# The up projection of a feed-forward block by Strassen's seven products

## The chip, the cores and the metric

The kernel runs on one core of a Trainium2 chip. The metric is the device time of one launch in microseconds (us), median of the runs. A core has five engines that run side by side, each in the order of its own program: TensorE (PE, matmuls, with PEld for the loads of its stationary operand), VectorE (DVE), ScalarE (ACT), GpSimd (POOL) and SyncE (SP, which only issues transfers here). They meet through semaphores. SBUF is the core's memory, PSUM holds the matmuls' sums.

## The reference, cut to what matters

One step of a decoder layer over 2048 prompt tokens and 8 sequences of 4 sample tokens (2080 in all), D_MODEL = 1024, D_FF = 2816, all float32. The change is in the first half of the feed-forward block:

```python
def _conv_ffn(h, prefix, w_up, w_conv, b_conv, w_down):
    up = h @ w_up                                   # [tokens, 1024] @ [1024, 2 * 2816]
    full = jnp.concatenate([prefix.astype(up.dtype), up], axis=1)
    l = up.shape[1]
    conv = b_conv
    for j in range(CONV_W):                         # CONV_W = 3
        conv = conv + full[:, j:j + l] * w_conv[j]
    gate, val = jnp.split(conv, 2, axis=-1)
    y = (jax.nn.gelu(gate) * val) @ w_down
    return y, full[:, -(CONV_W - 1):]
```

`h` is the RMS-normed residual; `prefix` is zero for the prompt. The rest (mixer, output projection, down projection, per-layer embedding) is the same in both kernels.

## The kernel before

`build` calls five phases, one after another: `phase_in`, `phase_mix`, `phase_up`, `phase_down`, `phase_ple`. Each writes one program for every engine; the order of work is written out by hand, there is no planner, and each phase ends with a barrier over the engines (L480, L481).

**Precision.** A float32 product is made of three matmuls in the format float32r: both operands are split into a rounded part (ACT copies) and the rest (DVE subtracts), and `wh*xh + wh*xl + wl*xh` is summed in PSUM. So every weight and every activation passes through ACT and DVE once.

**phase_up.** Features stand on the partitions, tokens in the columns. The tokens are five blocks of TB = 416 columns (NBLK = 5). First 17 tiles of 128 tokens are scaled (DVE, L2122), turned on TensorE (L2156), rounded by ACT (L2055) and split by DVE (L2132) into `xh`, `xl`, which stay in SBUF for the whole phase. Then come 22 values of j, each with two chunks of 128 features, kind 0 (the gate) and kind 1 (the value). A chunk is 5 blocks x 8 pieces of the contraction x 3 matmuls = 120 matmuls (`product`, L2163); in all 44 chunks, 5280 matmuls. The weights of a chunk are loaded by SP once (512 KB), multiplied by the norm's gain on POOL (L1942), rounded by ACT (L1988) and split by DVE (L2078).
Behind each block ACT copies the sums from PSUM to `up` (L2010), and makes the convolution's own tap with scale and bias (L2016). DVE adds the two other taps (`convolve`, L2094), ACT takes the gelu (L2025) and DVE multiplies gate and value (L2101). SP stores the result to `hidden` in DRAM. POOL keeps the last two columns of each feature for the state output (L1949, L1950) and puts the samples' prefix in place (L1957).
The loop runs j = 1 to 21 with one program body per engine (Fori). At its end the kernel before copies one piece from `conv` for phase_down (L1978), which otherwise begins on data prefetched to `lanes`.

## Time and profile before

| | |
|---|---|
| runs, us | 2674.16, 2676.24, 2678.44 |
| median | 2676.24 us |
| profiled execution, span | 2675.9 us |
| phase_up, from its first to its last matmul (L2156 and L2163) | 870.4 to 1887.0 us |
| TensorE's mean granted clock | 0.987 of 2.4 GHz |

The profile comes from one execution. A row's duration runs from an instruction's start to its end, and pipelined instructions overlap, so how fast an engine takes them is read from their starts. "Idle before" is the time for which the engine stood still, with what ended it.

### The profile page before, as it was taken

To read this page: it belongs to the slowest core of one execution; us is meant where nothing else is said; L and a number is where in the kernel's file an instruction comes from. 1 tells how busy PE (TensorE), PEld (TensorE's weight loads), DVE (VectorE), ACT (ScalarE), POOL (GpSimd) and SP (SyncE) were. 2 spreads that over 40 slices of the span, in tenths; PEclk is the share of its full clock that TensorE was granted. 3 is DMA by queue.
4 is the path that set the end of the run, shared out by engine and by line. 5 is a ranking of instruction groups with operands and counts; after the bars stand their busy time and mean duration, and the time that the engine had idled before them with its cause. 6 is when DMAs were issued, how large, how long until landed. Compare 5 with 4: busy or idle time off the path is not lost. (4 is left out here: it accounts for less than half of the span.)

```text
span 2675.9 us, 37166 instructions
## 1 busy us (share of the span) xinstructions
PE 2606.4 (97%) x13774; PEld 2346.5 (88%) x13774; DVE 1040.3 (39%) x1725; ACT 878.8 (33%) x1796; POOL 495.0 (18%) x608
## 2 busy tenths in 40 slices
PE   8999999989998999999999999999899999999998
PEld 6789899878776999999999999999688878887887
DVE  4200000277983644444444444343521243334332
ACT  4311111244553533333333333333412142233322
POOL 1100100144654011111111111111000013231222
PEclk9999999998999999999999999999999999999999
DMA  5211222463344311111111111112543476653221
GB/s 169 86 63 59 71 67 68 124 167 109 116 128 145 125 51 41 54 41 54 38 57 38 57 35 59 35 52 77 182 120 102 117 242 180 198 153 119 71 88 43
DMA packets 269574, 254.35 MB, mean 95 GB/s; under 512 B 22792, under 2 KB 229356, under 8 KB 269452
## 3 DMA queue, kind: packets, MB, share of 16 engines
...
q8 instruction: 51, 0.84, 0.1%
...
## 5 line engine op out<-in xcount | busy, mean ns | idle before, releaser
L2163 PE MATMUL up_acc<-xh,up_wh 128*128 128x416 f32 x1760 | 620.1, 352 | 0.0
L2163 PE MATMUL up_acc<-xl,up_wh 128*128 128x416 f32 x1760 | 617.1, 351 | 0.0
L2163 PE MATMUL up_acc<-xh,up_wl 128*128 128x416 f32 x1760 | 616.7, 350 | 0.0
L2094 DVE SCALAR_TENSOR_TENSOR up_conv<-up_up,ffn_features,up_conv 128x416 f32<-128x416 f32 (+1 forms) x440 | 284.0, 645 | 570.1 <-ACT up_conv L2016 557.9
L2163 PEld LDWEIGHTS up_acc<-xh,up_wl 128*128 128x128 f32 x1760 | 330.6, 188 | 4.0
L2163 PEld LDWEIGHTS up_acc<-xl,up_wh 128*128 128x128 f32 x1760 | 331.1, 188 | 2.7
L2163 PEld LDWEIGHTS up_acc<-xh,up_wh 128*128 128x128 f32 x1760 | 330.2, 188 | 2.7
L2010 ACT ACTIVATE up_up<-up_acc 128x416 f32<-128x416 f32 (+1 forms) x220 | 113.0, 514 | 606.5 <-PE up_acc L2163 606.5
L2696 PE MATMUL down_acc<-ple_wh,ple_sh 128*128 128x512 f32 x704 | 276.1, 392 | 15.1 <-DVE ple_wl L2518 11.0
L2696 PE MATMUL down_acc<-ple_wh,ple_sl 128*128 128x512 f32 x704 | 275.2, 391 | 0.0
L2696 PE MATMUL down_acc<-ple_wl,ple_sh 128*128 128x512 f32 x704 | 275.2, 391 | 0.0
L1949 POOL COPY tail<-up_up 128x2 f32 (+1 forms) x44 | 22.8, 517 | 816.2 <-ACT up_conv L2016 816.2
L2696 PEld LDWEIGHTS down_acc<-ple_wh,ple_sh 128*128 128x128 f32 x704 | 132.9, 189 | 44.5 <-DVE ple_sl L2534 9.3
L2528 DVE TENSOR_TENSOR ple_sl<-lanes,ple_sh 128x2816 fp32r<-128x2816 f32 x31 | 102.2, 3296 | 177.8 <-ACT ple_sh L2428 177.8
L2696 PEld LDWEIGHTS down_acc<-ple_wh,ple_sl 128*128 128x128 f32 x704 | 132.8, 189 | 27.7
L2696 PEld LDWEIGHTS down_acc<-ple_wl,ple_sh 128*128 128x128 f32 x704 | 133.0, 189 | 27.4
L339 ACT ACTIVATE in_outs<-in_acc 128x416 f32<-128x416 f32 (+3 forms) x86 | 47.1, 548 | 328.5 <-PE in_acc L461 180.0
L2016 ACT ACTIVATE up_conv<-up_acc,ffn_features 128x416 f32<-128x416 f32 x220 | 154.8, 704 | 0.0
L280 DVE TENSOR_TENSOR in_wl<-in_raw,in_wh 128x1024 fp32r<-128x1024 f32 x16 | 25.5, 1606 | 312.4 <-ACT in_wh L332 312.4
L461 PE MATMUL in_acc<-in_xh,in_wh 128*128 128x416 f32 x384 | 135.1, 352 | 0.0
L461 PE MATMUL in_acc<-in_xl,in_wh 128*128 128x416 f32 x384 | 134.6, 350 | 0.0
L461 PE MATMUL in_acc<-in_xh,in_wl 128*128 128x416 f32 x384 | 134.3, 350 | 0.0
...
## 6 DMA issues: line engine op xcount, KB each, us to landing
...
hidden<-up_conv SPq DMA_DIRECT2D x110, 208.0 KB, 1.9
...
```

The lines of the kernel that those rows point to most:

```text
L280: nc.vector.tensor_tensor(wl[:, slot[n]], raw(n)[:, :, :], wh[:, slot[n]].bitcast(F32), ALU.subtract).then_inc(ready, 1)
L339: nc.scalar.activation(out[bank][rows, 0:width], acc[rows, 0:width], func)\
L461: last = nc.tensor.matmul(acc[bank][:, 0:TB], w[:, s, k, :], x[:, k, b * TB:(b + 1) * TB], start=(k == 0 and p == 0), stop=(k == KC - 1 an ...
L1949: nc.gpsimd.tensor_copy(tail[:, at, 0:2].rearrange("p a c -> p (a c)"), up[NBLK - 1][:, LAST:LAST + 2])
L2010: nc.scalar.activation(up[b][:, 2:2 + prompt], a[:, 0:prompt], ACT.Copy)
L2016: nc.scalar.activation(conv[b][:, :], a[:, 0:TB], ACT.Identity, scale=taps[:, at, 2:3].rearrange("p a c -> p (a c)"), bias=bias[:, at]).th ...
L2094: last = nc.vector.scalar_tensor_tensor(out=out, in0=x(c), in1=out, scalar=taps[:, at, c:c + 1].rearrange("p a c -> p (a c)"), op0=ALU.mul ...
L2163: last = nc.tensor.matmul(acc[b][:, 0:TB], w[kind][:, k, :], x[:, k, b * TB:(b + 1) * TB], start=(k == 0 and p == 0), stop=(k == KC - 1 an ...
L2528: nc.vector.tensor_tensor(sl[s][:, :, :], raw[s][:, :, :], sh[s][:, :, :].bitcast(F32), ALU.subtract).then_inc(split, 1)
L2696: last = nc.tensor.matmul(acc[s][:, :], x[s][:, k, :], ww[:, k, :], start=(k == 0 and p == 0), stop=(k == FC - 1 and p == 2))
```

## The change

It replaces all of `phase_up`. The up projection is one product of weights (1024 x 5632) and tokens (1024 x 2080). It is now cut into 2 x 2 blocks: the contraction into two halves of 512 (K1, K2), the 256 features of a j into gate and value (128 each), the tokens into a left and a right half. Eight block products of the plain scheme become seven, on sums of blocks (the Winograd form of Strassen's algorithm, called units 1 to 7 in the code). The four results are made from the seven by sums: some in PSUM, where a second unit is added to the first, the others by DVE out of PSUM and SBUF.

The tokens are taken in three passes (PASSES) of 696, 696 and 688 columns, in halves of 348, 348 and 344 (HALF). A step g (0 to 65) is one j of one pass. Its seven units have 4 pieces of the contraction x 3 matmuls each, of 348 or 344 columns: 84 matmuls. PE's order in a step is 1, 5, 4 of the step before, 6, 2, 3, 7. Weights are loaded, rounded and split anew in each pass (132 loads of 512 KB where there were 44), into a ring of 8 units (`ah`, `al`, RING); the norm's gain is put on the tokens when they come out of PSUM (`lay`), not on the weights.

Per step, POOL makes four sums of weight blocks, 128 x 512 each (`first_sums`, `later_sums`), and the product of gate and value, which DVE made before. ACT rounds seven 128 x 512 pieces, copies four results of 348 columns out of PSUM, makes two own taps and the gelu on 696 columns. DVE splits the seven pieces, adds three results out of PSUM (`gates_left`, `gates_right`, `values_right`) and makes the four other taps on 696 columns. Per pass, POOL makes four sums of token blocks (128 x 1392 each), ACT rounds seven token blocks and DVE splits them. In the last pass the samples' columns add four 32-wide taps to a step on DVE and six small copies on POOL, and a tap waits for `saved`, which POOL gives after `save(g, kind)`. Everything is unrolled. phase_mix no longer prepares the first weights; phase_down's first data come from one transfer.

The diff's core, with repeated parts left out:

```diff
-        self.raw, self.wh, self.wl = [], [], []
-        for kind in range(2):
-            self.raw.append(sb(f"raw{kind}", [P, KC, P]))
-            self.wh.append(sb(f"wh{kind}", [P, KC, P], F32R))
-            self.wl.append(sb(f"wl{kind}", [P, KC, P], F32R))
+        self.raw = [[sb(f"raw{i}{kind}", [P, KC, P]) for kind in range(2)] for i in range(2)]
+        self.sums = sb("sums", [P, 4, 4, P])
...
-                if t == NT + 2:
-                    pool.wait_ge(up.raw_in[0], 16)
-                    nc.gpsimd.tensor_tensor(up.raw[0][:, :, :], up.raw[0][:, :, :], bcast(up_gain, P), ALU.mult)\
-                        .then_inc(up.gained, 1)
...
+UNITS = 7
+PASSES = 3
+HALF = [348, 348, 344]
+FROM = [0, 2 * 348, 4 * 348]
+STEPS = PASSES * FC
+RING = 8
...
+        def piece(m, g):
+            gates, values = raw[g % 2]
+            return {1: gates[:, 0:4, :], 2: gates[:, 4:8, :], 4: values[:, 4:8, :], 5: sums[:, 0], 6: sums[:, 1],
+                    3: sums[:, 2], 7: sums[:, 3]}[m]
+        def token_block(m, p):
+            return {1: turned_x[0][:, :, left(p)], 2: turned_x[1][:, :, left(p)], 3: turned_x[1][:, :, right(p)],
+                    4: turned_x[1][:, :, left(p)], 5: turned_x[0][:, :, right(p)], 6: t2[:, :, left(p)],
+                    7: t3[:, :, left(p)]}[m]
...
+            def load_w(g, kind):
+                if g >= 2:
+                    sp.wait_ge(weight_sums, 4 * (g - 2) + 4)
+                    sp.wait_ge(a_ready, unit_at(g - 2, (2, 4)[kind]) + 1)
+                sp.dma_start(raw[g % 2][kind][:, :, :], w_view[:, :, kind * FF + g % FC * P:kind * FF + (g % FC + 1) * P])\
+                    .then_inc(raw_in[g % 2][kind], 16)
...
+            for g in range(STEPS):
+                if g + 2 < STEPS:
+                    load_w(g + 2, 0)
+                    load_w(g + 2, 1)
...
+                if g >= 1:
+                    store(g - 1)
...
+            def weight_sum(g, n, m, out, a, b, op):
+                if g >= 1:
+                    pool.wait_ge(a_ready, unit_at(g - 1, m) + 1)
+                nc.gpsimd.tensor_tensor(out, a, b, op).then_inc(weight_sums, 1)
+            def first_sums(g):
+                gates, values = raw[g % 2]
+                for kind in range(2):
+                    pool.wait_ge(raw_in[g % 2][kind], 16 * (g // 2 + 1))
+                weight_sum(g, 1, 5, sums[:, 0], values[:, 0:4, :], values[:, 4:8, :], ALU.add)
+                pool.wait_ge(weight_sums, 4 * g + 1)
+                weight_sum(g, 2, 6, sums[:, 1], sums[:, 0], gates[:, 0:4, :], ALU.subtract)
+            def later_sums(g):
+                gates, values = raw[g % 2]
+                pool.wait_ge(weight_sums, 4 * g + 2)
+                weight_sum(g, 3, 3, sums[:, 2], gates[:, 4:8, :], sums[:, 1], ALU.subtract)
+                weight_sum(g, 4, 7, sums[:, 3], gates[:, 0:4, :], values[:, 0:4, :], ALU.subtract)
...
+            def right_sums(p):
+                k1, k2 = turned_x
+                for h in range(2):
+                    pool.wait_ge(laid[h], tiles_to(p))
+                pool.wait_ge(scaled, tiles_to(p))
+                nc.gpsimd.tensor_tensor(t3[:, :, left(p)], k2[:, :, right(p)], k1[:, :, right(p)], ALU.subtract)\
+                    .then_inc(token_sums, 1)
...
+                nc.gpsimd.tensor_tensor(k1[:, :, right(p)], k1[:, :, right(p)], k1[:, :, left(p)], ALU.subtract)\
+                    .then_inc(token_sums, 1)
+                pool.wait_ge(token_sums, 4 * p + 2)
+                nc.gpsimd.tensor_tensor(t2[:, :, left(p)], k2[:, :, right(p)], k1[:, :, right(p)], ALU.subtract)\
+                    .then_inc(token_sums, 1)
+            def left_sum(p):
+                pool.wait_ge(b_ready, block_at(p, 2) + 1)
+                pool.wait_ge(token_sums, 4 * p + 3)
+                nc.gpsimd.tensor_tensor(turned_x[1][:, :, left(p)], turned_x[1][:, :, left(p)], t2[:, :, left(p)],
+                                        ALU.subtract).then_inc(token_sums, 1)
...
+            def save(g, kind):
+                p, f, here = pass_of(g), g % FC + kind * FC, up[g % 2][kind]
+                pool.wait_ge((gate_right, val_right)[kind], g + 1)
+                if g >= FC:
+                    pool.wait_ge(prefixed[kind], prefixes(g))
+                n = prompts(p)
+                copy = nc.gpsimd.tensor_copy(tail[:, f, 0:2], here[:, n:n + 2])
+                if p == PASSES - 1:
+                    own = here[:, 2 + n:2 + n + TS].rearrange("p (q c) -> p q c", c=SL)
+                    nc.gpsimd.tensor_copy(tail[:, f, 2:18].rearrange("p (q c) -> p q c", c=2), own[:, :, SL - 2:SL])
+                    if g > 2 * FC:
+                        pool.wait_ge(convolved[kind], g)
+                    nc.gpsimd.tensor_copy(up_s[kind][:, :, 2:2 + SL], own)
+                    copy = nc.gpsimd.tensor_copy(up_s[kind][:, :, 0:2], prefix[:, f, :].rearrange("p (q c) -> p q c", c=2))
+                copy.then_inc(saved[kind], 1)
...
+                nc.gpsimd.tensor_tensor(conv[g % 2][1][:, 0:n], conv[g % 2][1][:, 0:n], conv[g % 2][0][:, 0:n], ALU.mult)\
+                    .then_inc(made, 1)
...
+            for g in range(STEPS):
+                p, j = pass_of(g), g % FC
+                set_prefix(g)
...
+                if j == 0 and p > 0:
+                    left_sum(p)
+                if g >= 1:
+                    save(g - 1, 1)
+                    product(g - 1)
+                if g + 2 < STEPS:
+                    first_sums(g + 2)
+                save(g, 0)
+                if g + 2 < STEPS:
+                    later_sums(g + 2)
+                if j == FC - 3 and p + 1 < PASSES:
+                    right_sums(p + 1)
...
+            for g in range(STEPS):
+                ahead_of = split_steps(g)
+                p, opens, ends = pass_of(g), g % FC == 0 and g > 0, g % FC == FC - 1 and g + 1 < STEPS
...
+                keep_one(g)
...
+                round_weights(*ahead_of[0])
+                if g + 1 < STEPS:
+                    round_weights(*ahead_of[1])
+                if g > 0:
+                    keep_five(g)
+                    gelu(g - 1)
+                    values_left(g - 1)
...
+                if g > 0:
+                    own_tap(g - 1, 1)
...
+            def split_weights(g, m):
+                q = unit_at(g, m)
+                dve.wait_ge(a_high, q + 1)
+                nc.vector.tensor_tensor(al[:, q % RING], piece(m, g), ah[:, q % RING].bitcast(F32), ALU.subtract)\
+                    .then_inc(a_ready, 1)
...
+                nc.vector.tensor_tensor(here, cross[:, 0:n], here, ALU.add).then_inc(gate_right, 1)
...
+            def tap(g, kind, c):
+                p, f = pass_of(g), g % FC + kind * FC
+                n = prompts(p)
+                if c == 1:
+                    dve.wait_ge(tapped[kind], g + 1)
+                    dve.wait_ge(prefixed[kind], prefixes(g))
+                    if p == PASSES - 1:
+                        dve.wait_ge(saved[kind], g + 1)
...
+            for g in range(STEPS):
+                ahead_of = split_steps(g)
+                p, opens, ends = pass_of(g), g % FC == 0 and g > 0, g % FC == FC - 1 and g + 1 < STEPS
+                if g > 0:
+                    values_right(g - 1)
+                    tap(g - 1, 0, 1)
...
+                split_weights(*ahead_of[0])
+                if g > 0:
+                    tap(g - 1, 0, 0)
...
+                if g + 1 < STEPS:
+                    split_weights(*ahead_of[1])
...
+                if g > 0:
+                    tap(g - 1, 1, 1)
+                if g + 1 < STEPS:
+                    split_weights(*ahead_of[2])
+                if g > 0:
+                    tap(g - 1, 1, 0)
+                i = tile_at(g)
+                if i is not None:
+                    lay(i)
...
+                if g + 1 < STEPS:
+                    split_weights(*ahead_of[3])
+                gates_left(g)
+                if g + 1 < STEPS:
+                    split_weights(*ahead_of[4])
...
+                if g + 1 < STEPS:
+                    split_weights(*ahead_of[5])
+                gates_right(g)
+                if g + 1 < STEPS:
+                    split_weights(*ahead_of[6])
+                if ends:
+                    split_block(p + 1, 3)
...
+            def unit(g, m, acc, opens, closes):
+                p, q = pass_of(g), unit_at(g, m)
+                if g % FC == 0:
+                    pe.wait_ge(b_ready, block_at(p, m) + 1)
+                pe.wait_ge(a_ready, q + 1)
+                for k in range(4):
+                    for i, (a, b) in enumerate(((ah, bh), (ah, bl), (al, bh))):
+                        last = nc.tensor.matmul(acc[:, 0:HALF[p]], a[:, q % RING, k, :], b[:, m - 1, k, left(p)],
+                                                start=(opens and k == 0 and i == 0), stop=(k == 3 and i == 2),
+                                                skip_group_check=True)
+                last.then_inc(done, 1)
...
+            def four(g):
+                pe.wait_ge(val_right, g + 1)
+                unit(g, 4, chain[g % 2], False, True)
+            def five(g):
+                if g >= 1:
+                    pe.wait_ge(gate_right, g)
+                unit(g, 5, cross, True, False)
...
+                one(g)
+                five(g)
+                four(g - 1)
+                six(g)
+                two(g)
+                three(g)
+                seven(g)
+            four(STEPS - 1)
```

On GpSimd a turn of the loop before (one gate chunk; `up4` is the last block's result) reads:

```order
L1949 COPY tail<-up_up4 128x2
L1950 ISA
L1950 COPY tail<-up_up_s 128x16
L1956 ISA
L1957 ISA
L1957 COPY up_up_s<-ffn_features 128x8x2
L1941 ISA
L1942 TENSOR_TENSOR up_raw0<-up_raw0,gains 128x1024
```

There are two such turns in a j, one large operation each. In the change, one whole step of the second pass stands there instead (`raw00` and `raw01` are gate and value weights, `conv1x` the step before):

```order
L2081 COPY up_up00<-tail 128x2
L2081 COPY up_up01<-tail 128x2
L2091 COPY tail<-up_up11 128x2
L2107 TENSOR_TENSOR up_conv11<-up_conv11,up_conv10 128x696
L2032 TENSOR_TENSOR up_sums<-up_raw01 128x512
L2032 TENSOR_TENSOR up_sums<-up_sums,up_raw00 128x512
L2091 COPY tail<-up_up00 128x2
L2032 TENSOR_TENSOR up_sums<-up_raw00,up_sums 128x512
L2032 TENSOR_TENSOR up_sums<-up_raw00,up_raw01 128x512
```

The large operations of three steps' span have gone from two to fifteen, and each reads two SBUF operands. On VectorE a stretch of the loop before reads (taps, and the split of a weight chunk):

```order
L2094 SCALAR_TENSOR_TENSOR up_conv0<-up_up0,ffn_features,up_conv0 128x416 x2
L2078 TENSOR_TENSOR up_wl1<-up_raw1,up_wh1 128x1024
L2094 SCALAR_TENSOR_TENSOR up_conv1<-up_up1,ffn_features,up_conv1 128x416 x2
L2094 SCALAR_TENSOR_TENSOR up_conv2<-up_up2,ffn_features,up_conv2 128x416 x2
```

In the change, from the first gate result added out of PSUM to the last tap of the value (`up10`, `up11` are gate and value of one step):

```order
L2344 TENSOR_TENSOR up_up10<-up_second,up_up10 128x348
L2307 TENSOR_TENSOR up_al<-up_raw00,up_ah 128x512
L2307 TENSOR_TENSOR up_al<-up_sums,up_ah 128x512
L2351 TENSOR_TENSOR up_up10<-up_cross,up_up10 128x348
L2307 TENSOR_TENSOR up_al<-up_sums,up_ah 128x512
L2358 TENSOR_TENSOR up_up11<-up_chain1,up_up11 128x348
L2371 SCALAR_TENSOR_TENSOR up_conv10<-up_up10,ffn_features,up_conv10 128x696
L2307 TENSOR_TENSOR up_al<-up_raw10,up_ah 128x512
L2371 SCALAR_TENSOR_TENSOR up_conv10<-up_up10,ffn_features,up_conv10 128x696
L2307 TENSOR_TENSOR up_al<-up_sums,up_ah 128x512
L2371 SCALAR_TENSOR_TENSOR up_conv11<-up_up11,ffn_features,up_conv11 128x696
L2307 TENSOR_TENSOR up_al<-up_raw01,up_ah 128x512
```

The weights' splits now stand between all other operations, one every second row. `up_second`, `up_cross` and `up_chain` lie in PSUM, all other operands in SBUF.

## Rows read from the trace of the kernel before
**Rows 1.** Page of the profile, part 1: TensorE's busy time, share of the span, instructions.
```profile
PE 2606.4 (97%) x13774; PEld 2346.5 (88%) x13774; DVE 1040.3 (39%) x1725; ACT 878.8 (33%) x1796; POOL 495.0 (18%) x608
```
**Rows 2.** Busy time by stretch: length, engines' busy us (instructions), granted clock, DMA share, GB/s.
```profile
870.00:881.00 11.00, 7.69 (x49) 6.73 (x49) 8.52 (x14) 5.83 (x11) 2.10 (x3) 0.80 0.75 248
881.00:918.00 37.00, 37.00 (x236) 35.98 (x234) 29.23 (x49) 22.95 (x48) 2.89 (x6) 1.00 0.42 130
918.00:1886.60 968.60, 968.60 (x5136) 959.47 (x5135) 402.23 (x663) 338.69 (x790) 121.37 (x169) 1.00 0.15 49
1886.60:1900.00 13.40, 4.37 (x12) 3.19 (x11) 7.84 (x14) 7.72 (x15) 0.65 (x2) 0.68 0.32 103
```
**Rows 3.** Groups by shape, TensorE: tiles, shapes, count, busy us, mean ns, idle before.
```profile
L2163 PE MATMUL up_acc<-xh,up_wh 128*128 128x416 f32 x1760 | 620.1, 352 | 0.0
```
**Rows 4.** Timeline of TensorE in phase_mix, 256-column matmuls: start us, duration us.
```profile
814.71 0.28 PE L948 MATMUL mix_o_acc<-mix_square_h,mc_average 128*128 128x256 f32 x1
814.83 0.28 PE L948 MATMUL mix_o_acc<-mix_square_l,mc_average 128*128 128x256 f32 x1
814.95 0.28 PE L948 MATMUL mix_o_acc<-mix_square_h,mc_average 128*128 128x256 f32 x1
```
**Rows 5.** Chain that ended last: start us, duration us; 24 matmuls of 512 columns.
```profile
2431.72 5.45 PE ple_gate_acc L2924 x24
```
**Rows 6.** Groups by shape, VectorE.
```profile
L2094 DVE SCALAR_TENSOR_TENSOR up_conv<-up_up,ffn_features,up_conv 128x416 f32<-128x416 f32 x352 | 229.5, 652 | 442.5 <-ACT up_conv L2016 431.8 <-DVE up_conv L2094 0.2
...
L2518 DVE TENSOR_TENSOR ple_wl<-up_x_area,ple_wh 128x512 fp32r<-128x512 f32 x40 | 25.8, 688 | 5.2 <-ACT ple_wh L2418 5.1
...
L2094 DVE SCALAR_TENSOR_TENSOR up_conv<-up_up_s,ffn_features,up_conv 128x32 f32<-128x32 f32 x88 | 21.6, 246 | 0.0
```
**Rows 7.** Timeline of VectorE, phase_up's opening: two 512-wide operations that read PSUM.
```profile
873.15 1.28 DVE L2132 TENSOR_TENSOR xl<-up_turn,xh 128x512 fp32r<-128x512 f32 x2
```
**Rows 8.** Groups by shape, ScalarE.
```profile
L2016 ACT ACTIVATE up_conv<-up_acc,ffn_features 128x416 f32<-128x416 f32 x220 | 154.8, 704 | 0.0
...
L2428 ACT ACTIVATE ple_sh<-lanes 128x2816 fp32r<-128x2816 f32 x31 | 79.2, 2554 | 17.2 <-DMA lanes<-hidden 17.2
L2025 ACT ACTIVATE up_gates<-up_conv 128x416 f32<-128x416 f32 x110 | 61.2, 560 | 27.3 <-DVE up_conv L2094 27.3
...
L2418 ACT ACTIVATE ple_wh<-up_x_area 128x512 fp32r<-128x512 f32 x40 | 23.7, 626 | 10.5 <-DMA up_x_area<-in_w_down 9.9
```
**Rows 9.** One line's instructions, GpSimd, 512 wide: duration ns min/median/max, first and last start.
```profile
L1371 POOL TENSOR_TENSOR mix_square_l<-mix_square,mix_square_h x16: 1264/1277/2844, 535.8 to 829.4; 128x512 fp32r<-128x512 f32 x16
```
**Rows 10.** The same for GpSimd's line of 1024 columns.
```profile
L1362 POOL TENSOR_TENSOR mix_y<-mix_y,mix_res x17: 2327/2348/2441, 588.3 to 865.9; 128x1024 f32<-128x1024 f32 x16, 32x1024 f32<-32x1024 f32 x1
```
**Rows 11.** Timeline of GpSimd around four operations of phase_down.
```profile
2224.06 5.12 POOL L2644 TENSOR_TENSOR rows_area<-rows_area,down_area 128x1024 f32<-128x1024 f32 x1 [1.69 <-DVE rows_area L2601]
...
2239.20 2.42 POOL L2644 TENSOR_TENSOR rows_area<-rows_area,down_area 128x1024 f32<-128x1024 f32 x1 [1.70 <-DVE rows_area L2601]
```
**Rows 12.** Timeline of VectorE in the same stretch.
```profile
2223.82 3.08 DVE L2528 TENSOR_TENSOR ple_sl<-lanes,ple_sh 128x2816 fp32r<-128x2816 f32 x1
...
2240.23 4.33 DVE L2528 TENSOR_TENSOR ple_sl<-lanes,ple_sh 128x2816 fp32r<-128x2816 f32 x1 [1.18 <-ACT ple_sh L2428]
```
**Rows 13.** Timeline of GpSimd in phase_mix.
```profile
705.00 1.28 POOL L1371 TENSOR_TENSOR mix_square_l<-mix_square,mix_square_h 128x512 fp32r<-128x512 f32 x1
```
**Rows 14.** Timeline of VectorE in phase_mix, same moment; its inputs are PSUM and SBUF.
```profile
704.99 1.41 DVE L1607 SCALAR_TENSOR_TENSOR mix_y<-mix_out_acc,mix_rstd,mix_gain_rows 128x512 f32<-128x512 f32 x2 [1.30 <-POOL mix_rstd L80]
```
**Rows 15.** Timeline of GpSimd in phase_up's loop: a small copy.
```profile
1324.11 0.20 POOL L1957 COPY up_up_s<-ffn_features 128x16 f32 x1 [0.94 <-DVE up_conv L2094]
```
**Rows 16.** One tile's instructions (up_raw): its transfers, issue to landing.
```profile
DMA to landing us min/median/max: 3.7/3.9/8.8
```
**Rows 17.** Timeline of TensorE, phase_up begins.
```profile
870.40 2.79 PE L2156 MATMUL up_turn<-ident,up_gates 128*128 128x128 f32 x12 [8.28 <-PEq L481]
```
**Rows 18.** Timeline of ScalarE, phase_down begins.
```profile
1893.44 0.84 ACT L2504 ACTIVATE ple_sh<-lanes 128x768 fp32r<-128x768 f32 x1 [5.24 <-PEq L481]
```

648 lines of the change are left out of this document (381 added, 267 removed).

## The prediction
> **What bounds the kernel now.** First the page's busy times, to see who has no slack: TensorE is busy for 2606.4 of 2675.9 us, VectorE for 39% [rows 1]. Then the stretches, to see where phase_up lies: 870.3 to about 887 us before phase_down, and between 918.0 and 1886.6 TensorE has no gap at all, with the clock at 1.00 of 2.4 GHz, while VectorE works 402 and GpSimd 121 of 968.6 us [rows 2]; the groups of the matmuls show 0.0 idle before them [rows 3]. So phase_up is bound by TensorE's matmuls, 5136 instructions in 968.6 us, 188.6 ns each at 416 columns [rows 2]. The other engines wait for it and have more than half their time free.
>
> **What a narrower matmul costs.** The change trades 5280 matmuls of 416 columns for 66 x 84 = 5544 of 348 or 344. Their pace lies between two rows: 256 columns start every 0.12 us, each with its own load of 128 x 128 [rows 4], 416 every 0.1886 [rows 2]. On the line between them 348 columns take 0.159 and 344 take 0.158 us. (The group of 512 columns, 24 in 5.45 us, is 0.227 [rows 5] and lies near the same line: no floor by the weight loads is near.) A step of 84 matmuls would be 13.4 us, in the last pass 13.25. Over the whole phase that is 5544 x 0.159 = 880 against 5280 x 0.1886 = 996 us: TensorE alone would win 116 us.
>
> The Trainium skill, page TensorE: Matmul & The Clock Gate, section Back-to-back issue gap, gives N/2.4 + 2.5 ns for a warm matmul, 147.5 ns at 348 columns. For 416 columns it gives 175.8, where the rows have 188.6 [rows 2]; by the page a step of matmuls would be 12.4 us. The sum below does not use it.
>
> **What the other engines have to do in 13.4 us.** This is the part that decides. Durations, from slopes between rows:
> - VectorE. A split of 128 x 512 is 0.69 [rows 6], and starts 0.6 after the one before (two 512-wide operations take 1.28 together [rows 7]). A tap over 696 columns: 0.652 at 416 and 0.246 at 32 [rows 6] give 1.06 ns a column, so 0.95, and 0.86 from start to start. A sum of 348 columns out of PSUM is about 0.43 from start to start. A step: 7 x 0.6 + 4 x 0.86 + 3 x 0.43 = 8.9 us.
> - GpSimd. 128 x 512 with two inputs takes 1.26 [rows 9], 1024 columns 2.33 [rows 10]: 2.08 ns a column, so the product of 696 takes 1.65. A small copy 0.2 [rows 15]. A step: 4 x 1.26 + 1.65 + 3 or 4 copies = 7.4 us; in the last pass four or six copies more, 8.2.
> - ScalarE, at 0.84 ns a column (2816 and 512 columns): 7 x 0.63 for the rounding, 4 copies of 348 x 0.50, two own taps of 0.70 + 280 columns = 0.94, gelu 0.56 + 280 columns = 0.80 [rows 8]: 9.1 us.
>
> Each alone fits into 13.4 us. But **VectorE and GpSimd do not run at once.** Where GpSimd's 1024-column operation begins 0.24 us after a VectorE operation with two SBUF inputs, it takes 5.12 us and ends 2.28 us after the other; where it begins first, it takes 2.42 and the VectorE operation takes 4.33 in place of 3.08 [rows 11, 12]. Each waits until the other is through, less about 0.13 us. Where VectorE reads one of its inputs from PSUM, both run at their own pace (1.28 us on GpSimd [rows 13], and 1.41 for two on VectorE [rows 14]). In the kernel before GpSimd has so little to do in phase_up that this costs nothing. In the change the 7 splits and the 4 taps, all with two SBUF inputs, and GpSimd's 5 large operations and copies must share one step: 7 x 0.6 + 4 x 0.86 = 7.6, and 4 x 1.13 + 1.52 + 0.6 = 6.7, together 14.3 us, over TensorE's 13.4.
>
> On this the Trainium skill has two rules that differ. Advanced Engine Details and Errata, section Mode Summary, names only VectorE instructions in a 2-port mode as those that block GpSimd; by that the splits and taps would pass freely and the time would be that of the first rival. GPSIMD Engine Reference, section Key points, adds those with two SBUF inputs; the pairs above bear this one out [rows 11, 12].
>
> **The walk through a step.** The port is not the whole story, since the order is fixed. I follow passes 0 and 1 from T, the end of the value's last tap of step g-1 on VectorE. Split to 0.6; then the product, released at T, holds the port to 2.1 (the PSUM sum gates_left hides in it); two splits to 3.3. The value weights of step g+2, whose load is issued when the split before that tap is done (T - 0.9) and lands 3.9 us later [rows 16], are there at 3.1: weight sum 5 runs to 4.45 (gates_right hides), split to 5.05, weight sum 6 to 6.2 (values_right hides), tap to 7.1, split to 7.7, sum 3 to 8.9, tap to 9.8. Now ScalarE: gelu, values_left, one rounding, the own tap, 2.5 us, to 12.4; sum 7, a split and the copies fit in here. Tap, split, tap: 14.8 us, and the next T. TensorE waits in this: `five` of step g+1 waits for gates_right. So **14.8 us a step**. Bounds: 13.4 (TensorE, if the sums slip into ScalarE's 2.5 us) and 15.6 (0.05 us more at each of some 16 handovers).
>
> In pass 2 the gate's first tap of step g also waits for `saved`: GpSimd's four copies behind weight sum 6, behind the load. GpSimd goes on with sum 3 before VectorE gets the port, the taps are 1.1 us with their 32-wide part, and the same walk gives 17.4 us (16 to 18.6).
>
> **The other parts.**
> - Opening. Today the first turn starts at 870.4 after 8.28 us of barrier [rows 17], the first product at 881.0. In the change unit 1 can start at about 880, but unit 5 needs two sums of token blocks (1392 columns, 3.1 us each by the slope) after the sixth tile is laid at 16 us, a rounding and a split; then units 6, 3 and 7 wait in a row for blocks, left_sum and the first results. By the same walk step 0's seven units end some 44 us after 870.3, at 914 (910 to 918).
> - 13 token tiles within passes 0 and 1: 0.7 us each on VectorE, 9 us.
> - Two changes of pass: 7 block splits of 1392 columns (1.5 us each, 10.5) and 4 token sums (2.9 each with the port, 11.7), 22 us in the same port, of which a little hides: 20 each (14 to 25).
> - The last two steps have no weight sums: 13.5 each. The last `four`: 2.
> - End. Today from the last matmul to phase_down's first rounding 6.5 us pass [rows 2, 18]. Then in the change: values_left, own tap, two taps, the product on GpSimd, a store, where five small blocks shrank this before: 3 us more.
> - Nothing: phase_mix's missing split of the first weights hides behind its last matmuls. Three times the weight traffic is 1.35 MB in 14.8 us, 91 GB/s, where another stretch shows 248 [rows 2].
>
> **The sum**, in the profiled execution: 914 + 43 x 14.8 (636) + 9 + 2 x 20 + 20 x 17.4 (348) + 27 + 2 = 1976 us for the last matmul, where it is 1887 now; with the end +92. Span 2675.9 and median 2676.24 are the same to 0.02%, so the forecast is 2768 us. The break-even is a mean step of 14.1 us (1887 - 3 - 914 - 9 - 40 - 2 = 919 over 65 steps); TensorE's 13.4 is under it, the port's 14.8 and 17.4 over it. With all low bounds (14.0, 16, 14, 910) it is 2700, with all high ones 2845.
>
> **Rivals.**
> 1. *The port costs little and TensorE stays the bound.* For it: every engine alone has room. 914 - 2 + 43 x 13.4 + 13 x 1.1 for turns + 2 x 10 + 22 x 13.25 + 2 = 1816, with the end 2608 us, 68 faster. Against it the pairs [rows 11, 12], which are exact. 8%.
> 2. *Only the last pass is late.* The sums find their gaps in passes 0 and 1, and `saved` still makes 15.2 to 16 us steps: 1816 + 20 x 2 to 2.7, 2648 to 2665 us. 7%.
> 3. *In between*, steps of 13.8 and 16.3: 2672 to 2700. 7%.
> 4. *Slower still, by the clock.* In pass 2 TensorE would stand for 4 us of each 17.4; at phase_up's start the granted clock is 0.80 after a standstill of 8.28 [rows 2, 17]. At 1.2 GHz 344 columns take 0.287 us, 84 of them 24 us: over the port's 17.4. If TensorE falls to it in pass 2, +20 x 6.7, 2900 us. It decides from the point where the clock stays low through a whole step; the gaps of my walk are under 3 us each, the row's was 8.28. 5%.
>
> That the change does not do what it says is excluded: the counted program has 5544 matmuls of 348 and 344 columns.
>
> **How the numbers follow.** The forecast, the port and the fixed order as the bound, 2700 to 2845: 73%. Leaving out the first two rivals (15%) below and the last (5%) above gives 2672 to 2845 for 8 in 10. Within 0.2% (2671 to 2681; what a measurement of this kernel can't tell from no change): 2%. Faster: 15%. Slower: 83%.
>
> **What would show it.** In the profile after: phase_up's matmuls at 0.158 to 0.16 us from start to start within a unit; `five` waiting for VectorE's L2351 in nearly every step; L2307 and L2371 with means well over 0.69 and 0.95, L2032 over 1.26, since waiting for the port counts in their durations; steps of 14.8 us between 920 and 1600 and of 17 after. If TensorE shows next to no idle time before L2476, the port was over-rated. If the steps are 13.4 in passes 0 and 1 and long in pass 2, rival 2. If the clock column falls under 0.9 in pass 2, rival 4.

## The result, and the profile after

| | before | after |
|---|---|---|
| median of the runs, us | 2676.18 | 2828.05 |
| range of the runs, us | 2674.16 to 2678.44 | 2818.48 to 2828.40 |
| profiled execution, span, us | 2675.9 | 2826.7 |
| last matmul of phase_up starts, us | 1886.6 | 2032.8 |

The change makes the kernel slower by 5.6%: the ratio is 1.0559, 95% interval 1.0543 to 1.0575. The prediction was 2768 us in a range of 2672 to 2845. The direction and the range hold; of the loss of 152 us it foresaw 92.

First the engines' shares on the page, the line that answers to [rows 1]:

```profile
PE 2566.1 (91%) x14054; PEld 2292.3 (81%) x14054; DVE 1549.9 (55%) x2063; ACT 1072.2 (38%) x1969; POOL 1089.0 (39%) x1128
```

TensorE is busy for 40 us less and the span is 151 us longer; GpSimd's busy time has more than doubled. Then the busy time by stretch, answering to [rows 2]: steps 1 to 13 (pass 0, six of them with a token tile), steps 14 to 19 (pass 0, no tile), steps 45 to 64 (last pass). The columns are length, the engines' busy us with instructions, granted clock, DMA share and GB/s.

```profile
908.67:1139.07 230.40, 193.72 (x1141) 190.32 (x1141) 179.28 (x199) 110.26 (x207) 117.93 (x94) 0.93 0.30 95
1139.07:1225.62 86.55, 82.08 (x507) 80.16 (x506) 80.22 (x85) 45.87 (x84) 58.14 (x42) 1.00 0.31 92
1677.87:2013.51 335.64, 283.24 (x1683) 274.01 (x1682) 264.61 (x362) 153.20 (x281) 221.95 (x300) 0.96 0.30 89
```

A step runs from the first matmul of its unit 1 to that of the next; each boundary above is such a start. So six plain steps take 86.55 us, **14.42 a step**; the last pass takes 335.64 / 20 = **16.78 a step**; but the first stretch takes 17.72. Its single steps are 14.0 to 15.5 us where there is no tile and 20.4 to 21.8 where there is one. In the plain stretch VectorE is busy for 80.22 of 86.55 us.

The groups of the page (busy us, mean ns of one | idle before, releaser), answering to [rows 3, 6, 9]:

```profile
L2371 DVE SCALAR_TENSOR_TENSOR up_conv<-up_up,ffn_features,up_conv 128x696 f32<-128x696 f32 (+1 forms) x264 | 324.0, 1227 | 144.6 <-ACT up_conv L2219 112.2
L2476 PE MATMUL up_cross<-up_bh,up_ah 128*128 128x348 f32 (+1 forms) x528 | 183.5, 348 | 93.4 <-DVE up_up L2351 82.9
L2307 DVE TENSOR_TENSOR up_al<-up_sums,up_ah 128x512 fp32r<-128x512 f32 x264 | 267.5, 1014 | 0.0
L2107 POOL TENSOR_TENSOR up_conv<-up_conv 128x696 f32<-128x696 f32 (+1 forms) x66 | 133.7, 2026 | 345.1 <-DVE up_conv L2371 245.5
L2032 POOL TENSOR_TENSOR up_sums<-up_raw 128x512 f32<-128x512 f32 x132 | 218.6, 1656 | 81.7 <-DVE up_al L2307 71.3
```

A split of 128 x 512 takes 1014 ns in the mean where 688 was the price [rows 6], a sum on GpSimd 1656 where 1277 was [rows 9]. TensorE stands 82.9 us for `gates_right` (L2351) ahead of `five`, in 45 of the 66 steps.

Last, one step with a tile. The timeline of VectorE (start us, duration us, idle before and releaser):

```profile
1082.22 1.70 DVE L2307 TENSOR_TENSOR up_al<-up_sums,up_ah 128x512 fp32r<-128x512 f32 x1
1083.85 1.75 DVE L2323 TENSOR_SCALAR up_gates<-up_x_area,up_rstd 128x1024 f32<-128x1024 f32 x1
1085.52 0.51 DVE L2358 TENSOR_TENSOR up_up<-up_chain,up_up 128x348 f32<-128x348 f32 x1
1085.95 1.67 DVE L2371 SCALAR_TENSOR_TENSOR up_conv<-up_up,ffn_features,up_conv 128x696 f32<-128x696 f32 x1
1091.90 0.69 DVE L2307 TENSOR_TENSOR up_al<-up_raw,up_ah 128x512 fp32r<-128x512 f32 x1 [4.29 <-ACT up_ah L2153]
```

TensorE in the same step, without its products:

```profile
1085.65 1.97 PE L2465 MATMUL up_turn<-ident,up_gates 128*128 128x128 f32 x8 [6.08 <-DVE up_gates L2323]
```

The first three matmuls of unit 1, right behind the transposes:

```profile
1087.27 0.64 PE L2476 MATMUL up_chain<-up_bh,up_ah 128*128 128x348 f32 x1
1087.70 0.49 PE L2476 MATMUL up_chain<-up_bl,up_ah 128*128 128x348 f32 x1
1088.00 0.49 PE L2476 MATMUL up_chain<-up_bh,up_al 128*128 128x348 f32 x1
```

And ScalarE's first operation behind unit 1:

```profile
1090.89 0.46 ACT L2188 ACTIVATE up_up<-up_chain 128x348 f32<-128x348 f32 x1 [7.54 <-PE up_chain L2476]
```

TensorE has ended unit 7 and stands for 6.08 us until VectorE, with the last operation of its loop, has scaled the tile (L2323); only then come the eight transposes and unit 1. Unit 1 starts at 1087.27, and ScalarE copies its result from 1090.89 on, 3.6 us later, where a unit at the full clock takes 1.9: from 1087.27 to 1090.30 the granted clock is 0.50, the 1.2 GHz level, and the matmuls start 0.29 us apart instead of 0.16. (In the 26 steps 1 to 13 and 24 to 36, among which all 13 tiles fall, 118 of some 2184 matmuls start 0.2 to 0.4 us behind the one before; over the pace they add 14.9 us, 1.1 a tile. The granted clock of steps 1 to 13 as a whole is 0.93.) ScalarE rounds the next weights behind that copy, so VectorE then stands for 4.29 us. The delay goes once around all three engines, and the steps between two such ones, 14.0 to 15.5 us, win next to nothing of it back.

The scaling itself shows that one tensor in SBUF as input, beside a column of factors, can be enough for a wait: it begins 0.4 us behind the start of a sum on GpSimd and takes 1.75 us. In number 4 below, where GpSimd makes no sums, the same operation has a median of 0.75 us.

### The profile page after: what moved, and what is told of

It reads as the page before. It is cut to its first block and busy times, and to the rows that moved or that the text cites. A ratio compares the mean times of both kernels' runs of the same rounds, so it can differ in the third digit from the quotient of the medians.

```text
span 2826.7 us, 38265 instructions
## 1 busy us (share of the span) xinstructions
PE 2566.1 (91%) x14054; PEld 2292.3 (81%) x14054; DVE 1549.9 (55%) x2063; ACT 1072.2 (38%) x1969; POOL 1089.0 (39%) x1128
## 5 line engine op out<-in xcount | busy, mean ns | idle before, releaser
L2371 DVE SCALAR_TENSOR_TENSOR up_conv<-up_up,ffn_features,up_conv 128x696 f32<-128x696 f32 (+1 forms) x264 | 324.0, 1227 | 144.6 <-ACT up_conv L2219 112.2
L2476 PE MATMUL up_chain<-up_bh,up_ah 128*128 128x348 f32 (+1 forms) x1056 | 354.6, 336 | 26.5 <-ACT up_up L2202 19.1
L2476 PE MATMUL up_chain<-up_bl,up_ah 128*128 128x348 f32 (+1 forms) x1056 | 349.8, 331 | 0.0
L2476 PE MATMUL up_chain<-up_bh,up_al 128*128 128x348 f32 (+1 forms) x1056 | 348.4, 330 | 0.0
L3036 PE MATMUL down_acc<-ple_wh,ple_sh 128*128 128x512 f32 x704 | 276.1, 392 | 17.9 <-DVE ple_wl L2858 14.5
L2476 PE MATMUL up_cross<-up_bh,up_ah 128*128 128x348 f32 (+1 forms) x528 | 183.5, 348 | 93.4 <-DVE up_up L2351 82.9
L2307 DVE TENSOR_TENSOR up_al<-up_sums,up_ah 128x512 fp32r<-128x512 f32 x264 | 267.5, 1014 | 0.0
L2107 POOL TENSOR_TENSOR up_conv<-up_conv 128x696 f32<-128x696 f32 (+1 forms) x66 | 133.7, 2026 | 345.1 <-DVE up_conv L2371 245.5
L2032 POOL TENSOR_TENSOR up_sums<-up_raw 128x512 f32<-128x512 f32 x132 | 218.6, 1656 | 81.7 <-DVE up_al L2307 71.3
L2307 DVE TENSOR_TENSOR up_al<-up_raw,up_ah 128x512 fp32r<-128x512 f32 x198 | 211.1, 1066 | 54.1 <-ACT up_ah L2153 54.1
L2476 PEld LDWEIGHTS up_chain<-up_bh,up_ah 128*128 128x128 f32 x1056 | 209.6, 198 | 33.7 <-ACT up_up L2202 23.3
L2476 PEld LDWEIGHTS up_chain<-up_bl,up_ah 128*128 128x128 f32 x1056 | 208.7, 198 | 0.0
L2476 PEld LDWEIGHTS up_chain<-up_bh,up_al 128*128 128x128 f32 x1056 | 207.8, 197 | 0.0
```

Of the source, the lines that this page charges most:

```text
L2032: nc.gpsimd.tensor_tensor(out, a, b, op).then_inc(weight_sums, 1)
L2107: nc.gpsimd.tensor_tensor(conv[g % 2][1][:, 0:n], conv[g % 2][1][:, 0:n], conv[g % 2][0][:, 0:n], ALU.mult)\
L2307: nc.vector.tensor_tensor(al[:, q % RING], piece(m, g), ah[:, q % RING].bitcast(F32), ALU.subtract)\
L2371: last = nc.vector.scalar_tensor_tensor(out=out[:, 0:n], in0=up[g % 2][kind][:, c:c + n], in1=out[:, 0:n], scalar=taps[:, f, c:c + 1], op0 ...
L2476: last = nc.tensor.matmul(acc[:, 0:HALF[p]], a[:, q % RING, k, :], b[:, m - 1, k, left(p)], start=(opens and k == 0 and i == 0), stop=(k = ...
L3036: last = nc.tensor.matmul(acc[s][:, :], x[s][:, k, :], ww[:, k, :], start=(k == 0 and p == 0), stop=(k == FC - 1 and p == 2))
```

## The experiments

In all tables the ratio is to the kernel before, run beside it. "Plain" is the mean of steps 14 to 19, "tile" what one of the 13 tiles costs over plain steps (steps 1 to 13 and 24 to 36, less 26 plain ones, over 13), "last" the mean of steps 45 to 64. All three are read from the one profiled execution. Plain steps follow directly on a pass's tiles, so the first of them still hold what the tiles left behind; where that changes a reading, the text gives steps 17 to 19 as well.

| | us | ratio, 95% interval | plain | tile | last |
|---|---|---|---|---|---|
| the change | 2828.05 | 1.0559 (1.0543 to 1.0575) | 14.42 | 6.9 | 16.78 |
| 1 turn behind unit 6 | 2775.01 | 1.0360 (1.0342 to 1.0378) | 14.55 | 2.4 | 16.72 |
| 2 small sums | 2647.84 | 0.9897 (0.9881 to 0.9914) | 13.40 | 3.0 | 13.19 |
| 3 small and idle sums | 2721.87 | 1.0178 (1.0161 to 1.0195) | 13.40 | 2.9 | 16.61 |
| 4 sums, product on VectorE | 2664.84 | 0.9961 (0.9950 to 0.9972) | 13.40 | 4.2 | 13.21 |
| 5 both: 1 and 4 | 2629.03 | 0.9825 (0.9811 to 0.9839) | 13.40 | 1.0 | 13.21 |
| 6 token sums on VectorE too | 2615.03 | 0.9778 (0.9765 to 0.9792) | 13.52 | 0.8 | 13.17 |
| 7 copies saved first | 2825.02 | 1.0551 (1.0534 to 1.0568) | 14.19 | 7.5 | 16.77 |
| 8 product on VectorE | 2794.84 | 1.0441 (1.0425 to 1.0458) | 13.80 | 6.6 | 16.59 |
| 9 both: 7 and 8 | 2788.77 | 1.0421 (1.0405 to 1.0437) | 13.93 | 6.2 | 16.44 |
| 10 and later sums in the stand | 2752.90 | 1.0277 (1.0253 to 1.0301) | 13.48 | 5.7 | 15.77 |
| 11 later sums in the stand, alone | 2796.96 | 1.0453 (1.0426 to 1.0479) | 13.55 | 7.3 | 16.00 |

### 1. Where the tile is turned

```diff
-                i = tile_at(g)
-                if i is not None:
-                    turns(i)
                 one(g)
                 five(g)
                 four(g - 1)
                 six(g)
+                i = tile_at(g)
+                if i is not None:
+                    turns(i)
```

> The changed kernel with one edit: TensorE turns the token tile of a step behind unit 6 of that step, not ahead of unit 1. Theory A (TensorE stands at the step's head until VectorE, which puts the scaling at the very end of its loop, has scaled the tile; the 13 such steps take 20.9 us where the others take 14.6): the steps with a tile fall to about 16.4 us (14.6 and 1.1 for eight transposes, 0.7 on VectorE), 13 x 4.5 = 58 us less, about 2770 us; the granted clock in passes 0 and 1 returns to 1.00. Rival B (the tile costs by its work on VectorE and in the port, wherever the turn stands): steps with a tile stay over 19 us, 2810 us or more.

53 us less, where 58 were expected: 4.1 us for each of the 13 tiles. The granted clock of steps 1 to 13 goes from 0.93 to 0.99:

```profile
912.71:1118.91 206.20, 185.63 (x1140) 180.44 (x1141) 185.93 (x197) 107.04 (x207) 123.63 (x93) 0.99 0.34 104
```

The 2.4 us of the table are too low, since step 14, a "plain" one, takes 17.1 us here by the tile before it and lifts the mean. Counted over steps 1 to 14 and 24 to 38, against the change's own plain 14.42, a tile costs 3.0 us, and 6.9 in the change. So about 4 of the 6.9 us were TensorE standing for an operation at the end of VectorE's loop, with what follows from it; theory A holds. The 3 us that stay fall to 1.0 in number 5, without GpSimd's sums.

### 2 and 3. Is it GpSimd's work, or the wait for its result?

```diff
-                nc.gpsimd.tensor_tensor(out, a, b, op).then_inc(weight_sums, 1)
+                w = P if g < 1 else 4
+                nc.gpsimd.tensor_tensor(out[:, :, 0:w], a[:, :, 0:w], b[:, :, 0:w], op).then_inc(weight_sums, 1)
```

> The changed kernel with GpSimd's four sums of weight blocks cut to 4 of 128 columns of each piece from step 1 on (124 of 128 are left out); every wait and every other instruction stays. Theory P (the port that VectorE and GpSimd share, 14.3 us of work in it, sets the step): the port's work falls to 9.7 us, under TensorE's 13.4, so steps fall from 14.6 to 13.5 us in passes 0 and 1 and from 16.8 to 13.5 to 14.5 in the last pass; 29 us and 46 to 66 us less, with some from the steps with a tile: about 2725 us (2700 to 2745). Rival O (the fixed order of hand-overs between ACT, VectorE and TensorE sets it, not the port): 14.3 us or more and 16 or more, 2805 us or more.

The second of the pair adds idle work behind each small sum:

```diff
+                if 40 <= g < 62:
+                    pool.wait_ge(turned, 2 * len(tiles))
+                    if g > 40 or n > 1:
+                        pool.wait_ge(idle_sums, 4 * (g - 40) + n - 1)
+                    nc.gpsimd.tensor_tensor(xn[0][:, 0:512].rearrange("p (f c) -> p f c", c=16), prefix[:, 0:32, :],
+                                            prefix[:, 12:44, :], op).then_inc(idle_sums, 1)
```

> As the kernel with small sums, but for the sums of steps 40 to 61 GpSimd also makes one operation of 128 x 512 behind each small one, from constants into a spare buffer: full work in the port, and nobody waits for it, except GpSimd's own later operations. Theory P (the port's load): steps 39 to 42 go back to about 14.6 us and steps 46 to 59 to about 16.8 or more, so 45 to 60 us over the small sums in all. Rival L (what the small sums gave was that the rounding of the sums no longer waits for GpSimd's result): steps stay as with the small sums, within 10 us in all.

Numbers 2 and 3 leave out 124 of the 128 columns of every sum from step 1 on, so they do not compute the block; they only show what the sums cost. Small sums gave 180 us, more than the 103 that theory P had put down and outside its range: the tiles (6.9 to 3.0 each) and the changes of pass gained too, and the last pass went down to 13.19 us, which is TensorE alone. Busy time by stretch, steps 14 to 19 and 45 to 64 of the small sums:

```profile
1101.60:1181.99 80.39, 80.39 (x505) 80.39 (x505) 62.12 (x86) 49.81 (x84) 26.25 (x43) 1.00 0.36 104
1573.26:1837.03 263.77, 263.74 (x1682) 263.47 (x1681) 214.31 (x362) 164.99 (x280) 141.41 (x301) 1.00 0.38 112
```

Steps 45 to 64 with the idle operations:

```profile
1577.89:1910.01 332.12, 281.67 (x1683) 272.52 (x1681) 263.01 (x365) 155.25 (x281) 220.43 (x365) 0.97 0.30 90
```

TensorE is busy for 80.39 of 80.39 us in plain steps of the small sums. With the idle operations, whose results nobody reads, steps 46 to 60 are 17.1 to 17.8 us long, and the three without them (62 to 64) 13.17. 74 us of the 180 are lost again, more than the 45 to 60 of theory P, and VectorE, with the same 362 to 365 instructions, is busy for 263.01 us instead of 214.31. It is GpSimd's work itself, not the wait for its sums: theory P holds, L falls. (One wait did come back with it: VectorE's for GpSimd's copies, 27.7 us in these 20 steps beside 4.2 with the small sums. Number 7 shows what removing that wait is worth.) Steps 38 to 42 say less: 13.40 three times, then 13.83 and 14.43, as VectorE first uses up its lead.

### 4 to 6. Taking the work off GpSimd

```diff
+                if 2 <= g + 1 < STEPS:
+                    other_sums(g + 1)
...
+                if g > 0:
+                    product(g - 1)
...
+                if g + 2 < STEPS:
+                    first_sum(g + 2)
```

In VectorE's loop the sums for units 6, 3 and 7 stand ahead of the value's first tap, the product behind the split for unit 6, the sum for unit 5 at the end; GpSimd makes none of them any more from step 2 on.

> The changed kernel with the four weight sums and the product of gate and value moved from GpSimd to VectorE: one sum behind the last split of the loop, three where VectorE waits for ScalarE's own tap, the product behind the split for unit 6. Same result as the changed kernel. VectorE has 4 x 0.6 + 0.75 us more, 12.0 us of work a step; GpSimd only its small copies. Theory P (GpSimd's two-input operations in the port are what costs): steps 13.5 us in passes 0 and 1 and 13.5 to 14.5 in the last, the steps with a tile still long: about 2730 us (2710 to 2755). Rival O (the order of hand-overs on VectorE sets the step, and more work on it makes it longer): 15 us or more, 2830 us or more.

Better than theory P's range of 2710 to 2755, 2664.84 us: both plain and last steps are TensorE's own 13.40 and 13.21. VectorE has five more operations a step and loses nothing by it. Its splits and taps, by shape:

```profile
L2335 DVE TENSOR_TENSOR up_al<-up_sums,up_ah 128x512 fp32r<-128x512 f32 x264 | 181.7, 689 | 0.0
L2399 DVE SCALAR_TENSOR_TENSOR up_conv<-up_up,ffn_features,up_conv 128x696 f32<-128x696 f32 x176 | 176.5, 1003 | 19.9 <-ACT up_conv L2221 19.7
```

The mean split is 689 ns, as in [rows 6], against 1014 in the change. Rival O, that more work on VectorE lengthens the step, falls.

> Both edits together: the sums and the product on VectorE, and the tile turned behind unit 6. With the sums on VectorE a step with a tile still costs 4.2 us over the plain 13.40. Theory A (most of it is TensorE standing for the scaled tile): with the turn behind unit 6 it costs 1.1 for the transposes and little more, 13 x 3 to 3.5 less: about 2622 us (2612 to 2632), 2% under the kernel before. Rival B (VectorE's 1.8 us for a tile on top of 12.0 of 13.4 us cannot be hidden): half of it stays, 2640 us or more.

With the turn behind unit 6 as well, 2629.03 us, 1.75% under the kernel before (0.9825). A tile costs 1.0 us, where 4.2 stood: A holds. What is left over TensorE's steps is the opening and the changes of pass. There the port shows at its plainest. VectorE's timeline in step 20:

```profile
1174.30 3.60 DVE L2399 SCALAR_TENSOR_TENSOR up_conv<-up_up,ffn_features,up_conv 128x696 f32<-128x696 f32 x1
1177.83 3.68 DVE L2335 TENSOR_TENSOR up_al<-up_raw,up_ah 128x512 fp32r<-128x512 f32 x1
1181.43 3.88 DVE L2399 SCALAR_TENSOR_TENSOR up_conv<-up_up,ffn_features,up_conv 128x696 f32<-128x696 f32 x1
1185.23 0.68 DVE L2335 TENSOR_TENSOR up_al<-up_sums,up_ah 128x512 fp32r<-128x512 f32 x1
```

GpSimd's, with the three sums of token blocks:

```profile
1173.97 3.20 POOL L2059 TENSOR_TENSOR up_x_area<-up_turned_x 128x1392 f32<-128x1392 f32 x1
1177.24 3.70 POOL L2062 TENSOR_TENSOR up_turned_x<-up_turned_x 128x1392 f32<-128x1392 f32 x1
1181.03 3.54 POOL L2065 TENSOR_TENSOR up_x_area<-up_turned_x 128x1392 f32<-128x1392 f32 x1
```

A split of 0.68 us takes 3.68 when it is issued 0.6 us after GpSimd has begun: the two engines take turns, one whole operation each.

```diff
-                if j == FC - 3 and p + 1 < PASSES:
-                    right_sums(p + 1)
...
+                if p + 1 < PASSES and FC - 6 <= g % FC <= FC - 4:
+                    right_sum(g % FC - (FC - 6), p + 1)
```

The lines taken out are GpSimd's, three sums in a row; those put in are VectorE's, one a step.

> The kernel with both edits, and in it the three sums of token blocks ahead of a change of pass (128 x 1392 each) moved from GpSimd, which makes them one behind the other in one step, to VectorE, one each in three steps. In the trace of both edits they take 3.2 to 3.7 us each and VectorE's two taps and a split between them 3.6 to 3.9 in place of 0.69 and 0.94; steps 20 and 42 are 18.7 and 19.3 us long in place of 13.4. Theory P: on VectorE they cost 1.5 each, in three steps with 1.4 us of slack: both steps go back to 13.4 to 14, 10 us less, 2619 us (2614 to 2623). Rival O (TensorE waits at the change of pass for the blocks' rounding and splits anyway and only waits there a little longer): within 3 us of both edits' 2629.

14 us less, where 10 were expected: steps 20 and 42, 18.7 and 19.3 us before, are 13.40, and the steps with a sum at most 0.5 us longer. VectorE's timeline has two of the sums so:

```profile
1150.93 1.60 DVE L2339 TENSOR_TENSOR up_turned_x<-up_turned_x 128x1392 f32<-128x1392 f32 x1
1164.83 1.60 DVE L2339 TENSOR_TENSOR up_x_area<-up_turned_x 128x1392 f32<-128x1392 f32 x1
```

At **2615.03 us this version beats both kernels**, the one before by 2.2% (0.9778, 0.9765 to 0.9792). What stays is step 0 (33.6 us) and one step of 25.7 to 25.8 us at each change of pass.

### 7 to 9. Two small edits in the last pass

```diff
+                if p == PASSES - 1:
+                    save(g, 0)
                 if g + 2 < STEPS:
                     first_sums(g + 2)
-                save(g, 0)
+                if p < PASSES - 1:
+                    save(g, 0)
```

> The changed kernel with one edit: in the last pass GpSimd saves the samples' columns of the gate ahead of the sums for units 5 and 6, where it does so behind them. Theory W (the tap's wait for these copies, 32 us in 20 steps in the trace, makes the last pass slower than the others): steps of the last pass fall from 16.8 to 15.3 us, 30 us less, about 2798 us. Rival P (GpSimd's and VectorE's work in the port is what fills the step; the same work in another order takes as long): steps stay over 16.4 us, 2820 us or more.

No difference (1.0551 beside 1.0559). The wait itself is gone. The waits in 1700 to 1900 us (total us, times, longest), first in the change:

```profile
DVE up_conv L2371 <- POOL up_up_s L2099: 19.3, 12, 3.5
```

With the copies saved first:

```profile
DVE up_conv L2374 <- POOL up_up_s L2099: 2.4, 12, 0.5
```

But VectorE is now busy for 292.79 us of the last pass instead of 264.61: the sums that used to run while it waited now lie across its taps. Theory W falls; the wait has come back as longer operations. The stretch of steps 45 to 64:

```profile
1681.44:2016.77 335.33, 283.38 (x1682) 274.23 (x1681) 292.79 (x362) 155.17 (x281) 217.85 (x300) 0.96 0.30 89
```

The second edit moves only the product (L2107) to VectorE, behind its split for unit 6, as in number 4.

> The changed kernel with only the product of gate and value moved from GpSimd (1.6 us in the port) to VectorE (0.75 us). Theory P: the port's work per step falls by 0.8 us and so do the steps, 14.5 to 13.7 in passes 0 and 1, 16.8 to 16.0 in the last: about 2785 us (2770 to 2800). Rival O (VectorE's chain of taps and splits is what sets the step, GpSimd's product lay beside it): the steps grow by 0.7 us, 2850 us or more.

2794.84 us, at the slow end of what P gave. The plain step falls by 0.62 us, near the 0.8 that leave the port, but the last pass by 0.19 only.

> The changed kernel with the two small edits together: the product on VectorE and, in the last pass, the samples' columns saved first. Alone the one made steps of the last pass 16.59, the other 16.77, where the changed kernel has 16.78. Theory D (two bounds of nearly equal length stand one behind the other there, the port's work and the tap's wait for GpSimd's copies, so each edit alone shows nothing): together 15.3 to 16.0 us, 2775 to 2785 us. Rival P (the wait never counted; the last pass is long by port work alone and the product moved little of it): 16.4 or more, 2793 us, as with the product alone.

16.44 and 2788.77 us, above theory D's 16.0 and 2785: D falls as well, and P's number for the step is met. But why should 0.8 us less in the port bring 0.3? VectorE's timeline of one step of the last pass shows it, the gate's taps first and then the value's:

```profile
1817.40 1.82 DVE L2379 SCALAR_TENSOR_TENSOR up_conv<-up_up,ffn_features,up_conv 128x656 f32<-128x656 f32 x1 [0.17 <-POOL up_up_s L2099]
1819.13 1.27 DVE L2383 SCALAR_TENSOR_TENSOR up_conv<-up_up_s,ffn_features,up_conv 128x32 f32<-128x32 f32 x1
1820.33 0.68 DVE L2315 TENSOR_TENSOR up_al<-up_raw,up_ah 128x512 fp32r<-128x512 f32 x1
1820.93 1.93 DVE L2379 SCALAR_TENSOR_TENSOR up_conv<-up_up,ffn_features,up_conv 128x656 f32<-128x656 f32 x1
1822.79 1.27 DVE L2383 SCALAR_TENSOR_TENSOR up_conv<-up_up_s,ffn_features,up_conv 128x32 f32<-128x32 f32 x1
...
1826.62 0.90 DVE L2379 SCALAR_TENSOR_TENSOR up_conv<-up_up,ffn_features,up_conv 128x656 f32<-128x656 f32 x1 [1.93 <-ACT up_conv L2220]
```

All four sums of GpSimd lie on the four operations of the gate (0.90 and 0.25 us without them), and right behind, VectorE stands 1.93 us for ScalarE with the port free. Whatever leaves the port, this stand stays.

### 10 and 11. GpSimd's work in VectorE's stand

```diff
             def later_sums(g):
                 gates, values = raw[g % 2]
+                if g >= 2:
+                    pool.wait_ge(convolved[0], g - 1)
```

> The kernel with the product on VectorE and the copies saved first, and one more edit: GpSimd's sums for units 3 and 7 wait until VectorE's gate taps are done, so that they begin where VectorE has one split to make and then stands 1.9 us for ScalarE in every step. In the trace of the two edits the four sums lie on VectorE's four tap operations (1.82, 1.27, 1.93, 1.27 us in place of 0.90 and 0.25), and none in that stand. Theory O (the total of work in the port is not what sets the last pass, but that GpSimd's share falls beside VectorE's work and not into its stand): steps of the last pass fall from 16.44 to about 15 us, with a little in passes 0 and 1 (13.8 to 13.5): about 2755 us (2745 to 2765). Rival P (the port's work as a whole sets the step, wherever it stands): 16.3 or more, 2785 us or more.

One added wait, 36 us faster: 2752.90 us, theory O's number, and outside P's. GpSimd's sum now starts as the gate's taps end. VectorE's timeline:

```profile
1814.92 0.68 DVE L2317 TENSOR_TENSOR up_al<-up_sums,up_ah 128x512 fp32r<-128x512 f32 x1
1818.93 0.90 DVE L2381 SCALAR_TENSOR_TENSOR up_conv<-up_up,ffn_features,up_conv 128x656 f32<-128x656 f32 x1 [3.33 <-POOL up_up_s L2101]
```

GpSimd's:

```profile
1815.08 1.67 POOL L2032 TENSOR_TENSOR up_sums<-up_raw,up_sums 128x512 f32<-128x512 f32 x1 [1.71 <-DVE up_conv L2385]
1816.72 1.28 POOL L2032 TENSOR_TENSOR up_sums<-up_raw 128x512 f32<-128x512 f32 x1
```

Plain steps come to 13.48, next to TensorE's 13.40. The last pass gets 15.77, not 15, a mean of steps of 14.3, 15.8 and 17.3 us: the sums are longer than the stand, and the value's copies, queued behind them, now hold VectorE for 3.33 us.

> The changed kernel with that edit alone: the sums for units 3 and 7 wait for the gate's taps. GpSimd still makes the product. Theory O: one of the two sums moves into VectorE's stand of 1.9 us; steps fall from 14.4 to 13.5 in passes 0 and 1 and from 16.8 to about 15.5 in the last: about 2775 us (2760 to 2795). Rival P: within 0.2 us a step, 2815 us or more. A third way, R: the later sums now come late for GpSimd's own queue (the copies and the next product behind them), and steps grow: over 2840 us.

2796.96 us, 31 less than the change, 2 past O's range. The plain step is 13.55 in place of 14.42, and steps 17 to 19 alone, farthest from the tiles, 13.70 in place of 14.51. In the last pass most steps are either near 14.5 or near 17.5 us, mean 16.00. R, which let the steps grow, falls. So in passes 0 and 1 about 0.8 us of a step came from the place of GpSimd's operations, with the same operations made.

## Why the prediction was right in direction and 60 us short

By its own terms, against the profiled execution:

| term | forecast | measured | difference |
|---|---|---|---|
| step 0 ends | 914 | 908.7 | -5 |
| 43 steps of passes 0 and 1 at 14.8, one at 17.4 | 654 | 637 (14.42, 16.78) | -17 |
| 13 token tiles | 9 | 90 | **+81** |
| two changes of pass (what is left of steps 1 to 44) | 40 | 42 | +2 |
| the next 20 steps | 344 | 335.6 | -8.5 |
| last step and `four` | 15.5 | 19.3 | +4 |
| last matmul of phase_up | 1976 | 2032.8 | +57 |
| with the end: span | 2768 | 2826.7 | +59 |

- **The cause was right.** The port that VectorE and GpSimd share makes the change slower than the kernel before. With GpSimd's sums made small the time falls below that of the kernel before (0.9897, for a kernel that leaves most of the sums out), with idle work in their place the last pass is long again, and with the sums on VectorE it is TensorE-bound. Rival 1's case, TensorE alone, needs the port empty; number 6 makes it nearly so and comes to 2615, where that rival had 2608. The Trainium skill's two rules, which the prediction set against each other, can be told apart: a plain subtract of two SBUF operands on VectorE waited 3 us for GpSimd (3.68 in place of 0.68), so the one in GPSIMD Engine Reference, Key points, holds here. The note of the Trainium skill in Advanced Engine Details and Errata, Mode Summary, speaks of 2-port instructions alone; the trace does not contradict it, but it is not the whole list.
- **TensorE's price was right.** 84 matmuls take 13.40 us where nothing holds them up, 0.1595 each; the forecast was 0.159. The Trainium skill's formula (TensorE: Matmul & The Clock Gate, Back-to-back issue gap) would give an estimate of 147.5 ns at 348 columns and 12.4 us a step. The page means it for an isolated matmul, which the prediction did not say; for a stream of weight loads and matmuls the same section gives about 131 ns at 512 columns. The traces agree with neither: 159.5 ns at 348 columns, 227 at 512 [rows 5].
- **The walk was right in size, and its account half right.** 14.42 and 16.78 us lie inside the bounds 13.4 to 15.6 and 16 to 18.6. But the port sum of 14.3 us that it leaned on is not a floor: number 11 has the same work in the port and 13.55 us a step (13.70 in steps 17 to 19). The prediction had this as a remark, the low bound "if the sums slip into ScalarE's 2.5 us". In the last pass it named the wait for `saved` as what adds to the step; number 7 removed that wait and nothing changed.
- **The step of the prediction that failed is "13 token tiles within passes 0 and 1: 0.7 us each on VectorE, 9 us".** It measured 6.9 each, 90 us. The term counted laying the tile and nothing else. It left out VectorE's scaling of 128 x 1024 (1.75 us with the port, 0.75 without), the transposes (1.1, which rival 1 did count), and above all the place of both: scaling is the last of VectorE's loop, turning the first of TensorE's, and VectorE's end of a loop lies behind TensorE's end of a step, since `five` already waits for `gates_right`. Unit 1 had been the cover for that lag; the turn takes the cover away. Number 1 gives about 4 of the 6.9 to this place. GpSimd's sums have a share that overlaps with it: with small sums and the turn left where it was, a tile costs 3.0, and with both edits (number 5) 1.0.
- **That the range holds is in part luck.** With 6.9 in place of 0.7 and all else as it stood, the prediction would have been 2849 us, past its upper end; the steps, forecast 25 us too long in all, made up for some of it.
- **A slip in the sum.** The low bounds as they are listed add up to 2690 us, not 2700, and with the walk's own low bound of 13.4 in place of 14.0 to 2664; the high ones give 2841, not 2845. Neither moves the forecast.
- **Rival 4** had the clock fall through whole steps of the last pass. It was 0.96 there. The drops are real but small: 116 of some 1680 matmuls start 0.2 to 0.4 us behind the one before, 13.9 us over the pace in 20 steps.
- Not settled: why plain steps differ between the change (14.42), number 1 (14.55) and number 7 (14.19), though the program of a plain step is the same. In the change and number 7 steps 17 to 19 are equal, 14.51 us, and the difference lies in the steps right behind the tiles; number 1 has 17.1 us in step 14 and 14.24 in steps 17 to 19. That the tiles leave VectorE with another lead is argued, not tried.
